# Half of the output product of a hybrid decoder layer in plain fp32 on the raw weight units

## The chip, the cores and the metric

The kernel runs on one Trainium2 chip, as one program on all 8 of its cores. There is no communication between the cores: each computes its own rows of the result and reads all the weights. The metric is device time in microseconds (us) of the slowest core. Fewer is better.

## The reference

One layer of a decoder with two kinds of mixing side by side, on 512 prompt rows and 8 single-token samples, all in fp32:

```
proj = rmsnorm(x) @ w_in                       # 2048 -> u_x (1024), u_gate (1024), u_pool (1024)
xc   = causal_conv(u_x)                        # width 4
h    = rg_lru(xc)                              # gated linear recurrence, 8 heads of 128
y_lru  = h * gelu(u_gate)
y_pool = (pooled(u_pool) @ w_pool) * pool_scale   # causal windows of 2, 4, 8, 16; 4 groups of 256
x  = x + concat(y_lru, y_pool) @ w_out         # 2048 -> 2048
f  = relu(rmsnorm(x) @ w_up)                   # 2048 -> 8192
x  = x + (f * f) @ w_down                      # 8192 -> 2048
y  = rmsnorm(x)
```

The change concerns y_pool and its half of the product with w_out.

## The kernel before

**Tiling.** Each core has 68 rows of its own (T = 68, prompt rows and samples) and, for the recurrence, a longer run of 512 columns ahead of them. Weights are not split over the cores, so every core streams all of them from HBM, 169 units of 128 x 2048 fp32 (1 MB), in the order of the list STREAM. The place of a unit in that list is called w here: w = 0 to 24 are the units of w_in and the one of w_pool (w = 22, which is the only one in WHOLE), w = 25 to 32 the eight of w_out for the pooled half, w = 33 to 40 the eight for the LRU half, w = 41 to 104 those of w_up (four blocks of 16), w = 105 to 168 those of w_down.

**A unit's way.** SyncE loads it into one of ten raw buffers (`raw`, RAW = 10). Four loads of x come ahead of the units, so that unit w takes the buffer that unit w-10 had, and its load waits until PE has used unit w-10 (lines 365 and 378). ScalarE rounds the unit to fp32r into one of three w_hi slots (split_high, line 663), after PE has used unit w-3. VectorE writes the rest, raw - w_hi, over the raw buffer (split_low, line 850). PE then makes three products of the halves in fp32r: high x high, low x high, high x low. In stream_rows (lines 467 to 478) these are 12 matmuls of 512 columns, with the 68 columns of an activation tile as weights and the unit as the moving operand; the last group waits for split_low. The units of WHOLE are not split and are multiplied in plain fp32 (pool_product, line 566).

**Orders written by hand.** PE's order is that of STREAM, with small products put in at named units: the pooling of the rows by window matrices (turn_pool, 16 records, line 562) after unit TURN_POOL_AT = 20, the turning of the gate rows (turn_gate, line 552) after unit 26, the turning of x2 (turn_x2, line 583) after unit 40. ScalarE and VectorE run one loop over w each, first the split of unit w, then whatever has w as its number: POOLED_AFTER = 21 copies the pooled rows out of PSUM, Y_POOL_AFTER = 24 makes y_pool, ROOT_AFTER[7] = 24 is the last head's square root, X2_AFTER = 41 the residual and the halves of x2, R2_AFTER = 47 the second norm. Every engine runs strictly in that order, so a step that waits holds all that stands behind it in the same loop.

**y_pool.** After the w_pool product ScalarE scales the eight 128 x 68 tiles out of PSUM into pool_hi (fp32r, y_pool_high, line 712), and VectorE writes pool_lo, the product less pool_hi (y_pool_low, line 1032). Output unit 24 + m waits for the m-th pool_lo (line 625).

The gpsimd queue loads x_rows and g_final (1.1 MB together) when the last unit of the gate, w = 24, is used.

Of the kernel before, what the change touches and what calls it, by code (L numbers as in the profile page):

```python
# [18 lines left out]
F32 = mybir.dt.float32  # L19
# [70 lines left out]
GATE_AT = [(6, 1), (7, 0), (8, 0), (9, 3), (12, 2), (15, 2), (19, 0), (22, 0)]  # L90
UX_BANK = [0, 1, 5, 0, 1, 0, 1, 0]

WHOLE = [INDEX["wp", 0]]

W_PARTS = 4
TOGETHER = 2
# [12 lines left out]
EVAC_AFTER = [4, 6, 6, 10, 12, 15, 18, 20]  # L109
GATES_AFTER = [8, 9, 11, 11, 14, 17, 21, 24]  # L110
DECAY_AFTER = [8, 9, 11, 11, 14, 17, 21, 24]
ROOT_AFTER = [8, 9, 11, 12, 14, 17, 21, 24]
SCAN_AFTER = [8, 9, 11, 12, 15, 18, 21, 24]

POOL_ROWS_AFTER = 20
TURN_POOL_AT = 20
POOLED_AFTER = 21
Y_POOL_AFTER = 24
GATE_ROWS_AFTER = 27
TURN_GATE_AT = 26  # L120
GELU_AFTER = 29
Y_LRU_AFTER = 32
X2_AFTER = 41
R2_AFTER = 47
RELU_AFTER = [e + 2 for e in UP_END]
F_AFTER = [e + 7 for e in UP_END]
F_TURN_AT = [e + 4 for e in UP_END]
# [16 lines left out]
def build(nc, d):  # L144
    with ExitStack() as ctx:
        def sem(name):
            return ctx.enter_context(nc.semaphore(name))
# [5 lines left out]
        def place(name, shape, dt=F32, offset=None):  # L153
            size = int(np.prod(shape[1:])) * (2 if dt == BF16 else 4)
            size = (size + 31) // 32 * 32
            if offset is None:
                offset = at[0]
                at[0] += size
            placed.append((name, shape, dt, offset))
            return offset + size  # L160
# [11 lines left out]

        after = place("pool_rows", [P, W_LRU], F32, x_at)
        after = place("windows", [P, len(WINDOWS), T], F32, after)
        after = place("pool_hi", [P, HEADS, T], F32R, after)
        after = place("pool_lo", [P, HEADS, T], F32R, after)
        assert after <= x_at + 4 * 6 * COLS
        after = place("pooled", [P, HEADS, T], F32, x_lo_at)
        assert after <= x_lo_at + 4 * 6 * COLS
# [12 lines left out]
        for name in ("xc0", "xc1", "xc2", "t_a0", "t_a1", "t_x"):  # L192
# [33 lines left out]
        b = {name: nc.alloc_sbuf_tensor_at(name, shape, dt, offset=base + off) for name, shape, dt, off in placed}  # L226
        raw, w_hi, x_hi, x_lo, w_rg = b["raw"], b["w_hi"], b["x_hi"], b["x_lo"], b["w_rg"]
        f_hi, f_lo, f_rows = b["f_hi"], b["f_lo"], b["f_rows"]
        lru_hi, lru_lo, pool_hi, pool_lo = b["lru_hi"], b["lru_lo"], b["pool_hi"], b["pool_lo"]
        gate_rows, pool_rows, gate, gelu = b["gate_rows"], b["pool_rows"], b["gate"], b["gelu"]  # L230
        pooled = b["pooled"]
        ext, xc, t_a, t_x = b["ext"], (b["xc0"], b["xc1"], b["xc2"]), (b["t_a0"], b["t_a1"]), b["t_x"]
# [37 lines left out]
        gate_copied, gate_squared, gate_arg, gate_tanh, gate_gelu, y_lru_ready = (  # L270
            sem("gate_copied"), sem("gate_squared"), sem("gate_arg"), sem("gate_tanh"), sem("gate_gelu"), sem("y_lru_ready"))
        lru_hi_ready, lru_lo_ready = sem("lru_hi_ready"), sem("lru_lo_ready")
        lasts_ready, pooled_ready, y_hi_ready, y_lo_ready = (
            sem("lasts_ready"), sem("pooled_ready"), sem("y_hi_ready"), sem("y_lo_ready"))
        x2_ready, x2_t, x2_hi_ready, x2_lo_ready = sem("x2_ready"), sem("x2_t"), sem("x2_hi_ready"), sem("x2_lo_ready")
        sumsq_ready, mean2_ready, root2_ready, r2_ready = (
            sem("sumsq_ready"), sem("mean2_ready"), sem("root2_ready"), sem("r2_ready"))
# [11 lines left out]
        def column(name, c):  # L289
            return vec[:, VEC[name] + c:VEC[name] + c + 1]  # L290
# [175 lines left out]
        def _(pe):  # L466
            def stream_rows(w, high, low, bank, rows, first, last):
# [9 lines left out]
                    mm = pe.matmul(ps[0:rows, bank + c, :], high, wl[:, c * BANK:(c + 1) * BANK], start=False, stop=last)  # L477
                mm.then_inc(unit_used, 1)

            def last_rows(high, low):  # L480

                wh, wl = split_of(LAST)
                for c in range(LAST_PARTS):
                    pe.wait_ge(last_hi, c + 1)
                    pe.matmul(ps[0:T, c, :], high, bank_part(wh, c), start=False, stop=False)
                    pe.matmul(ps[0:T, c, :], low, bank_part(wh, c), start=False, stop=False)
                    pe.wait_ge(last_lo, c + 1)
                    pe.matmul(ps[0:T, c, :], high, bank_part(wl, c), start=False, stop=True).then_inc(last_used, 1)
# [112 lines left out]
            for w, (kind, n) in enumerate(STREAM):  # L601
                for m in range(HEADS):
                    if (w, 0) == GATE_AT[m]:
                        gate_products(m)
                if kind == "ux" and n >= TOGETHER:
                    for r in range(X_UNITS):
                        for m in range(HEADS):
                            if r > 0 and (w, r) == GATE_AT[m]:
                                gate_products(m)
                        if (n, r) == SPREAD_AT:  # L610
                            spread_norm()
                        lru_input(w, n, slice(X_PER * r, X_PER * (r + 1)))
                elif kind in ("ga", "po"):
                    if (kind, n) == ("ga", 0):
                        pe.wait_ge(rstd_ready, 1)
                        pe.wait_ge(ext_ready, 3)
                    project(w, n, 4 if kind == "ga" else 6)
                elif kind == "wp":
                    pool_product(w)
                elif kind == "out":  # L620
                    if n == HEADS:
                        pe.wait_ge(ext_ready, HEADS)
                        pe.wait_ge(tanh_ready, 2 * HEADS)
                    if n >= HEADS:
                        pe.wait_ge(y_lo_ready, n - HEADS + 1)
                    else:
                        pe.wait_ge(lru_lo_ready, 1)
                    y_hi, y_lo = (lru_hi, lru_lo) if n < HEADS else (pool_hi, pool_lo)
                    stream_rows(w, y_hi[:, n % HEADS, :], y_lo[:, n % HEADS, :], 0, T, n == HEADS, w == OUT_END)
                    if w == OUT_END:  # L630
                        turn_x2()
                elif kind == "up":
                    blk, k = divmod(n, KC)
                    if blk == 0:
                        pe.wait_ge(x2_lo_ready, k + 1)
                    if k == 0 and blk >= 2:
                        pe.wait_ge(f_lo_ready, 4 * (blk - 1))
                    stream_rows(w, x2_hi[:, k, :], x2_lo[:, k, :], up_bank(blk), T, k == 0, k == KC - 1)
                elif kind == "down":
                    if n == 0:  # L640
                        pe.wait_ge(f_lo_ready, 4 * (BLOCKS - 1))
                    if n % 4 == 0:
                        pe.wait_ge(f_lo_ready, n // 4 + 1)
                    if w < LAST:
                        stream_rows(w, f_hi[:, n, :], f_lo[:, n, :], 0, T, n == 0, False)
                    else:
                        last_rows(f_hi[:, n, :], f_lo[:, n, :])
                if w == TURN_GATE_AT:
                    turn_gate()
                if w == TURN_POOL_AT:  # L650
                    turn_pool()
                for blk in range(BLOCKS):
                    if w == F_TURN_AT[blk]:
                        turn_f(blk)
# [3 lines left out]
        def _(act):  # L658
# [47 lines left out]
                act.wait_ge(gate_arg, 1)  # L706
                act.activation(gelu[:], gelu[:], ACT.Tanh, scale=SQRT_2_OVER_PI).then_inc(gate_tanh, 1)

            def y_pool_high():
                act.wait_ge(*used(INDEX["wp", 0]))  # L710
                for m in range(HEADS):
                    act.activation(pool_hi[:, m, :], ps[:, 6 + m // 4, m % 4 * T:(m % 4 + 1) * T], ACT.Copy,
                                   scale=column("pool_scale", m)).then_inc(y_hi_ready, 1)

            def x2_high():
                for k in range(KC):
# [54 lines left out]
            for w in range(TOGETHER, LAST):  # L771
# [26 lines left out]
                    act.activation(pooled[:].rearrange("p (b k) t -> p b (k t)", b=2), ps[:, 6:8, 0:4 * T],  # L798
                                   ACT.Copy).then_inc(pooled_ready, 1)
                if w == Y_POOL_AFTER:  # L800
                    y_pool_high()
                if w == GATE_ROWS_AFTER:
                    act.wait_ge(*used(GA_END))
                    for c in range(2):
# [38 lines left out]
        def _(dve):  # L843
# [182 lines left out]
                dve.wait_ge(lru_hi_ready, 1)  # L1026
                dve.tensor_tensor(lru_lo[:], gate[:], lru_hi[:].bitcast(F32), ALU.subtract).then_inc(lru_lo_ready, 1)

            def y_pool_low():
                for m in range(HEADS):  # L1030
                    dve.wait_ge(y_hi_ready, 4 * (m // 4 + 1))
                    dve.scalar_tensor_tensor(out=pool_lo[:, m, :], in0=ps[:, 6 + m // 4, m % 4 * T:(m % 4 + 1) * T],
                                             scalar=column("pool_scale", m), in1=pool_hi[:, m, :].bitcast(F32),
                                             op0=ALU.mult, op1=ALU.subtract).then_inc(y_lo_ready, 1)

            def residual():

                dve.wait_ge(*used(OUT_END))
# [47 lines left out]
            for w in range(TOGETHER, LAST):  # L1086
                if w not in WHOLE:
                    split_low(w)
                if w == TOGETHER:
                    fold_squares(X_UNITS - 1)  # L1090
                    conv_bases()
                if w == MEANS_AFTER:
                    first_means()
                if w == NORM_AFTER:
                    first_norm()
                for m in range(HEADS):
                    if w == EVAC_AFTER[m]:
                        empty_bank(m)
                        convolve(m)
                for m in range(HEADS):  # L1100
                    if w == DECAY_AFTER[m]:
                        decays(m)
                    if w == SCAN_AFTER[m]:
                        recur(m)
                if w == Y_POOL_AFTER:
                    y_pool_low()
                if w == GELU_AFTER:
                    gelu_argument()
                    gelu_of_gate()
                if w == Y_LRU_AFTER:  # L1110
                    lru_output()
                if w == X2_AFTER:
                    residual()
                if w == R2_AFTER:
                    second_norm()
                for blk in range(BLOCKS):
                    if w == F_AFTER[blk]:
                        f_low(blk)
# [150 lines left out]
```

## Time and profile before

| | us |
|---|---|
| median of 3 runs | 640.77 |
| lowest and highest | 637.26, 641.95 |
| profiled execution | 639.93 |
| its span, slowest core (0) | 637.7 |
| spans of all cores | 631.1 to 637.7 |
| PE busy (matmuls) | 586.8 (92%) |
| VectorE busy | 508.5 (80%) |
| ScalarE busy | 425.5 (67%) |
| GpSimd busy | 53.3 (8%) |
| HBM read | 184 MB per core, 290 GB/s over the span |

The busy share is a mean over stages with different limits. PE, the weight loads of PE (PEld), DVE (VectorE), ACT (ScalarE), POOL (GpSimd) and SP (SyncE) are the engines' names in the profile; PE's matmuls overlap, so that the start-to-start time of its groups says more than their duration. PEclk is the clock of TensorE that was granted, 1.00 being 2.4 GHz.

### The profile page before, as it was taken

The numbers are of one execution on the slowest core, as the hardware profiler recorded it, in microseconds if no ns is written. First come the engines' busy times: TensorE is split into PE (matmuls) and PEld (weight loads), VectorE is DVE, ScalarE is ACT, GpSimd is POOL, SyncE is SP. The second block draws the span as 40 slices with busy tenths as digits, with TensorE's granted clock in tenths as the row PEclk, the third lists the DMA queues.
The fourth block names the chain that finished last, engine by engine and source line by source line (L and its number), as shares of the span: only waits on it lengthen the run. The fifth ranks groups of instructions, "written<-read, shape, count | busy, mean of one in ns | idle before, by whom it ended". The sixth has DMA issues, their size and how long they took to land.

```text
span 637.7 us, 6430 instructions; the slowest of 8 cores (631.1 to 637.7 us)
## 1 busy us (share of the span) xinstructions
PE 586.8 (92%) x2504; PEld 358.7 (56%) x2504; DVE 508.5 (80%) x450; ACT 425.5 (67%) x347; POOL 53.3 (8%) x45
## 2 busy tenths in 40 slices
PE   4789798999989998999999999999999999999991
PEld 4567466777765555556556556545544554545450
DVE  5599898888898889888888879778767777777784
ACT  3662597867598758878678677667666666566662
POOL 1230000000210000004003021014000000000003
PEclk7999898999999999999999999999999999999997
DMA  8999832565599999999999999999999999999951
GB/s 132 280 312 356 320 132 67 198 193 160 187 272 297 338 346 343 347 343 315 343 346 344 347 329 332 342 338 344 344 332 331 344 341 348 339 329 345 346 183 35
DMA packets 29981, 185.23 MB, mean 290 GB/s; under 512 B 3295, under 2 KB 3583, under 8 KB 10104
## 3 DMA queue, kind: packets, MB, share of 16 engines
q1 hardware_dynamic: 29408, 183.23, 86.6%
q0 software_dynamic: 544, 1.60, 0.9%
q8 instruction: 20, 0.33, 0.2%
q14 instruction: 9, 0.07, 0.0%
HBM read 184.04 MB, written 0.78 MB: 290 GB/s over the span
## 4 chain that ended last, share of the span: by engine, by line
PE 44%; DMA 30%; DVE 14%; ACT 7%; issue 2%; SPq 1%; ACTq 0%; DVEq 0%
DMA raw<-w_down 28%; PE ps L477 10%; PE ps L472 9%; PE ps L474 9%; PE ps L521 8%; DVE raw_lo L850 7%; ACT w_hi L663 3%; PE ps L498 3%; PE ps L533 2%; DMA raw<-x_cols 2%; PE ps L504 1%; DVE x_lo L1080 1%; DVE raw_lo L1072 1%; SPq L386 1%; DVE rstd L854 1%
## 5 line engine op out<-in xcount | busy, mean ns | idle before, releaser
L850 DVE TENSOR_TENSOR raw_lo<-raw,w_hi 128x2048 fp32r<-128x2048 f32 x165 | 378.5, 2313 | 86.5 <-ACT w_hi L663 86.3
L663 ACT ACTIVATE w_hi<-raw 128x2048 fp32r<-128x2048 f32 x165 | 313.8, 1917 | 121.0 <-DMA raw<-w_down 72.8
L477 PE MATMUL ps<-raw_lo,f_hi 128*68 128x512 f32 x252 | 71.0, 403 | 6.7 <-DVE raw_lo L850 5.9
L472 PE MATMUL ps<-w_hi,f_hi 128*68 128x512 f32 x252 | 69.5, 397 | 1.9 <-ACT w_hi L663 1.5
L472 PE MATMUL ps<-w_hi,x_hi 128*68 128x512 f32 x256 | 69.8, 394 | 1.1 <-ACT w_hi L663 1.1
L477 PE MATMUL ps<-raw_lo,x_hi 128*68 128x512 f32 x256 | 69.5, 393 | 0.5 <-DVE raw_lo L850 0.4
L474 PE MATMUL ps<-w_hi,x_lo 128*68 128x512 f32 x256 | 69.4, 393 | 0.0
L521 PE MATMUL ps<-x_hi,w_hi 128*128 128x512 f32 x128 | 55.0, 430 | 15.6 <-DVE x_lo L1080 12.5
L474 PE MATMUL ps<-w_hi,f_lo 128*68 128x512 f32 x252 | 68.3, 393 | 0.0
L477 PEld LDWEIGHTS ps<-raw_lo,f_hi 128*68 128x68 f32 x252 | 30.9, 138 | 43.3 <-DVE raw_lo L850 29.1
L521 PE MATMUL ps<-x_hi,raw_lo 128*128 128x512 f32 x128 | 52.2, 408 | 0.0
L521 PE MATMUL ps<-x_lo,w_hi 128*128 128x512 f32 x128 | 52.0, 407 | 0.0
L472 PEld LDWEIGHTS ps<-w_hi,f_hi 128*68 128x68 f32 x252 | 33.0, 138 | 30.4 <-ACT w_hi L663 11.2
L477 PEld LDWEIGHTS ps<-raw_lo,x_hi 128*68 128x68 f32 x256 | 34.9, 138 | 25.4 <-DVE raw_lo L850 2.6
L472 PEld LDWEIGHTS ps<-w_hi,x_hi 128*68 128x68 f32 x256 | 34.9, 138 | 24.6 <-DVE x_lo L1045 1.4
L474 PEld LDWEIGHTS ps<-w_hi,x_lo 128*68 128x68 f32 x256 | 35.3, 138 | 23.7
L474 PEld LDWEIGHTS ps<-w_hi,f_lo 128*68 128x68 f32 x252 | 34.7, 138 | 23.4
L455 POOL TENSOR_TENSOR f_rows<-f_rows 68x512 f32<-68x512 f32 x16 | 29.8, 1891 | 194.6 <-ACT f_rows L734 194.6
L521 PEld LDWEIGHTS ps<-x_hi,w_hi 128*128 128x128 f32 x128 | 25.5, 199 | 25.3 <-issue 17.7
L696 ACT ACTIVATE xc<-ext,vec 128x512 f32<-128x512 f32 x8 | 6.5, 816 | 37.5 <-DVE ext L949 37.5
L521 PEld LDWEIGHTS ps<-x_lo,w_hi 128*128 128x128 f32 x128 | 25.3, 198 | 6.5 <-issue 1.4
L521 PEld LDWEIGHTS ps<-x_hi,raw_lo 128*128 128x128 f32 x128 | 25.3, 198 | 5.7
(178 smaller groups left out, 505.1 us busy)
## 6 DMA issues: line engine op xcount, KB each, us to landing
raw<-w_up SPq DMA_DIRECT2D x64, 1024.0 KB, 15.0
raw<-w_down SPq DMA_DIRECT2D x63, 1024.0 KB, 25.8
raw<-w_in SPq DMA_DIRECT2D x16, 1024.0 KB, 13.3
raw<-w_out SPq DMA_DIRECT2D x16, 1024.0 KB, 8.4
raw<-w_ux SPq DMA_DIRECT2D x6, 1024.0 KB, 15.0
raw<-x_cols SPq DMA_DIRECT2D x3, 1024.0 KB, 15.0
raw<-w_ux SPq DMA_DIRECT2D x8, 256.0 KB, 13.2
raw<-x_cols SPq DMA_DIRECT2D x4, 256.0 KB, 9.7
```

The costliest lines, as they stand in the source:

```text
L386: sp.dma_start(bank_part(raw_slot(LOAD_OF["x", 0]), i), bank_part(d["x_cols"][0], i)).then_inc(first_x_in[i], 16)
L455: pool.tensor_tensor(part, part, part, ALU.mult).then_inc(f_squared, 1)
L472: pe.matmul(ps[0:rows, bank + c, :], high, wh[:, c * BANK:(c + 1) * BANK], start=first, stop=False)
L474: pe.matmul(ps[0:rows, bank + c, :], low, wh[:, c * BANK:(c + 1) * BANK], start=False, stop=False)
L477: mm = pe.matmul(ps[0:rows, bank + c, :], high, wl[:, c * BANK:(c + 1) * BANK], start=False, stop=last)
L498: pe.matmul(ps[0:GROWS, bank + c, :], x[:, k, HALO_AT:COLS], wh[:, i, c * BANK:(c + 1) * BANK], start=(k == 0 and x is x_hi), stop=False)
L504: mm = pe.matmul(ps[0:GROWS, bank + c, :], x_hi[:, k, HALO_AT:COLS], wl[:, i, c * BANK:(c + 1) * BANK], start=False, stop=(k == KC - 1))
L521: mm = pe.matmul(ps[:, UX_BANK[m], :], a[:, k, :], x[:, k, :], start=(k == 0 and t == 0), stop=(k == KC - 1 and t == 2))
L533: pe.matmul(ps[:, 2 + g, :], w_rg[:, m, g, :], xc[m % 3][:], start=True, stop=True).then_inc(gate_mm, 1)
L663: act.activation(split_of(w)[0], raw_of(w), ACT.Copy).then_inc(hi_ready, 1)
L696: act.activation(xc[m % 3][:], ext[:, 0:COLS], ACT.Identity, scale=column("conv_w", m), bias=column("conv_b", m)).then_inc(tap_ready, 1)
L850: dve.tensor_tensor(low, raw_of(w), high.bitcast(F32), ALU.subtract).then_inc(lo_ready, 1)
```

## The change

The eight output units of the pooled half (w = 25 to 32) join WHOLE: they are not split. PE multiplies them in plain fp32, four matmuls a unit, with one fp32 tile y_pool in place of pool_hi and pool_lo. VectorE's y_pool_low goes away, ScalarE's y_pool_high becomes scale_pool with an fp32 output. Five steps in the hand-written orders move: the square root of head 7 goes from unit 24 to 25 (behind scale_pool), turn_pool from 20 to 21, the residual and the halves of x2 from 41 to 42, the second norm from 47 to 48. The amount of data loaded is the same.

```diff
-WHOLE = [INDEX["wp", 0]]
+WHOLE = [INDEX["wp", 0]] + [INDEX["out", n] for n in range(HEADS, KC)]
...
-ROOT_AFTER = [8, 9, 11, 12, 14, 17, 21, 24]
+ROOT_AFTER = [8, 9, 11, 12, 14, 17, 21, 25]
...
-TURN_POOL_AT = 20
+TURN_POOL_AT = 21
...
-X2_AFTER = 41
-R2_AFTER = 47
+X2_AFTER = 42
+R2_AFTER = 48
...
-        after = place("pool_hi", [P, HEADS, T], F32R, after)
-        after = place("pool_lo", [P, HEADS, T], F32R, after)
+        after = place("y_pool", [P, HEADS, T], F32, after)
...
+            def stream_whole(w, y, rows, first, last):
+
+                pe.wait_ge(*landed(LOAD_OF["w", w]))
+                for c in range(4):
+                    mm = pe.matmul(ps[0:rows, c, :], y, bank_part(raw_of(w), c), start=first, stop=last)
                 mm.then_inc(unit_used, 1)
...
                     if n >= HEADS:
-                        pe.wait_ge(y_lo_ready, n - HEADS + 1)
+                        pe.wait_ge(y_pool_ready, n - HEADS + 1)
+                        stream_whole(w, y_pool[:, n - HEADS, :], T, n == HEADS, False)
                     else:
                         pe.wait_ge(lru_lo_ready, 1)
-                    y_hi, y_lo = (lru_hi, lru_lo) if n < HEADS else (pool_hi, pool_lo)
-                    stream_rows(w, y_hi[:, n % HEADS, :], y_lo[:, n % HEADS, :], 0, T, n == HEADS, w == OUT_END)
+                        stream_rows(w, lru_hi[:, n, :], lru_lo[:, n, :], 0, T, False, w == OUT_END)
...
-            def y_pool_high():
+            def scale_pool():
                 act.wait_ge(*used(INDEX["wp", 0]))
                 for m in range(HEADS):
-                    act.activation(pool_hi[:, m, :], ps[:, 6 + m // 4, m % 4 * T:(m % 4 + 1) * T], ACT.Copy,
-                                   scale=column("pool_scale", m)).then_inc(y_hi_ready, 1)
+                    act.activation(y_pool[:, m, :], ps[:, 6 + m // 4, m % 4 * T:(m % 4 + 1) * T], ACT.Copy,
+                                   scale=column("pool_scale", m)).then_inc(y_pool_ready, 1)
...
-            def y_pool_low():
-                for m in range(HEADS):
-                    dve.wait_ge(y_hi_ready, 4 * (m // 4 + 1))
-                    dve.scalar_tensor_tensor(out=pool_lo[:, m, :], in0=ps[:, 6 + m // 4, m % 4 * T:(m % 4 + 1) * T],
-                                             scalar=column("pool_scale", m), in1=pool_hi[:, m, :].bitcast(F32),
-                                             op0=ALU.mult, op1=ALU.subtract).then_inc(y_lo_ready, 1)
...
-                if w == Y_POOL_AFTER:
-                    y_pool_low()
```

## Rows read from the trace of the kernel before

**Rows 1.** Spans and mean granted clock of cores
```profile
core 0: 637.7 us, clock 0.977
```

**Rows 2.** Stretches of core 0: length, busy us (instructions) per engine, PEclk, DMA, GB/s
```profile
189.90:215.70 25.80, 24.36 (x112) 14.87 (x112) 22.16 (x21) 19.18 (x16) 1.21 (x3) 1.00 1.00 306
215.70:241.30 25.60, 24.13 (x111) 14.28 (x112) 22.92 (x15) 16.45 (x16) 0.00 (x0) 1.00 1.00 343
241.30:401.00 159.70, 158.56 (x725) 95.74 (x724) 136.10 (x89) 122.56 (x95) 20.14 (x12) 1.00 1.00 339
```

**Rows 3.** The chain that ended last: start, us, what
```profile
401.11 24.43 DMA raw<-w_down
...
590.60 25.29 DMA raw<-w_down
```

**Rows 4.** Groups of instructions: line, engine, tiles, shapes, count | busy us, mean ns | idle before
```profile
L850 DVE TENSOR_TENSOR raw_lo<-raw,w_hi 128x2048 fp32r<-128x2048 f32 x165 | 378.5, 2313 | 86.5 <-ACT w_hi L663 86.3
L663 ACT ACTIVATE w_hi<-raw 128x2048 fp32r<-128x2048 f32 x165 | 313.8, 1917 | 121.0 <-DMA raw<-w_down 72.8
...
L533 PE MATMUL ps<-xc,w_rg 128*128 128x512 f32 x32 | 16.9, 653 | 2.8 <-ACT t_x L673 2.8
```

**Rows 5.** One gate product pair on the chain that ended last: start, us
```profile
76.46 1.72 PE ps L533 x4
```

**Rows 6.** PE in order of time, output stage: start, us, instructions, [idle before]
```profile
187.09 1.09 PE L504 MATMUL ps<-raw_lo,x_hi 128*80 128x512 f32 x4
189.93 1.12 PE L472 MATMUL ps<-w_hi,pool_hi 128*68 128x512 f32 x4 [1.75 <-DVE pool_lo L1032]
...
193.30 1.15 PE L477 MATMUL ps<-raw_lo,pool_hi 128*68 128x512 f32 x4 [1.32 <-DVE raw_lo L850]
...
197.07 1.90 PE L552 MATMUL ps<-ident,gate_rows 80*128 80x68 f32 x16
198.77 1.12 PE L472 MATMUL ps<-w_hi,pool_hi 128*68 128x512 f32 x4
...
201.58 1.09 PE L472 MATMUL ps<-w_hi,pool_hi 128*68 128x512 f32 x4
...
204.35 1.10 PE L472 MATMUL ps<-w_hi,pool_hi 128*68 128x512 f32 x4
...
215.75 1.11 PE L472 MATMUL ps<-w_hi,lru_hi 128*68 128x512 f32 x4
...
218.97 1.09 PE L472 MATMUL ps<-w_hi,lru_hi 128*68 128x512 f32 x4
```

**Rows 7.** Weight loads issued in two stretches, and their us from issue to landing
```profile
L378 SPq DMA_DIRECT2D raw<-w_out x3: 327/328/328, 182.6 to 188.2; - x3
...
DMA to landing us min/median/max: 5.7/7.5/11.4
...
L378 SPq DMA_DIRECT2D raw<-w_up x6: 327/328/328, 244.3 to 259.7; - x6
...
DMA to landing us min/median/max: 8.8/9.3/9.9
```

**Rows 8.** Stretches of 2 us: PEclk, DMA share, GB/s; cores 0, 0 and 2
```profile
182.00:184.00 2.00, 1.00 0.52 193
192.00:194.00 2.00, 1.00 0.89 299
...
190.00:192.00 2.00, 0.50 0.77 197
```

**Rows 9.** ScalarE in order of time around y_pool
```profile
175.82 0.61 ACT L798 ACTIVATE pooled<-ps 128x544 f32<-128x544 f32 x1
...
185.86 1.75 ACT L712 ACTIVATE pool_hi<-ps,vec 128x68 fp32r<-128x68 f32 x8
```

**Rows 10.** ScalarE and PE in order of time around the residual
```profile
239.87 3.43 ACT L718 ACTIVATE x_hi<-ps,vec 128x68 fp32r<-128x68 f32 x16 [4.89 <-PE ps L583]
...
245.25 1.12 PE L472 MATMUL ps<-w_hi,x_hi 128*68 128x512 f32 x4 [0.95 <-ACT w_hi L663]
```

More of the change, by code:

```diff
@@ L228, in build @@
         f_hi, f_lo, f_rows = b["f_hi"], b["f_lo"], b["f_rows"]
-        lru_hi, lru_lo, pool_hi, pool_lo = b["lru_hi"], b["lru_lo"], b["pool_hi"], b["pool_lo"]
+        y_pool, lru_hi, lru_lo = b["y_pool"], b["lru_hi"], b["lru_lo"]
         gate_rows, pool_rows, gate, gelu = b["gate_rows"], b["pool_rows"], b["gate"], b["gelu"]
@@ L272, in build @@
         lru_hi_ready, lru_lo_ready = sem("lru_hi_ready"), sem("lru_lo_ready")
-        lasts_ready, pooled_ready, y_hi_ready, y_lo_ready = (
-            sem("lasts_ready"), sem("pooled_ready"), sem("y_hi_ready"), sem("y_lo_ready"))
+        lasts_ready, pooled_ready, y_pool_ready = sem("lasts_ready"), sem("pooled_ready"), sem("y_pool_ready")
         x2_ready, x2_t, x2_hi_ready, x2_lo_ready = sem("x2_ready"), sem("x2_t"), sem("x2_hi_ready"), sem("x2_lo_ready")
@@ L478, in stream_rows @@
                 mm.then_inc(unit_used, 1)
+            def stream_whole(w, y, rows, first, last):
+                pe.wait_ge(*landed(LOAD_OF["w", w]))
+                for c in range(4):
+                    mm = pe.matmul(ps[0:rows, c, :], y, bank_part(raw_of(w), c), start=first, stop=last)
+                mm.then_inc(unit_used, 1)
             def last_rows(high, low):
@@ L800, in _ @@
                 if w == Y_POOL_AFTER:
-                    y_pool_high()
+                    scale_pool()
                 if w == GATE_ROWS_AFTER:
```

## The prediction

> **What bounds the kernel now.** I read the spans of the cores first: the time is that of core 0, 637.7 us, at a mean granted clock of 0.977, so that TensorE's clock takes little of it [rows 1]. Then the table of stretches. From the first output unit on, the 16 DMA engines are busy for a share of 1.00 in every stretch, at 306, 343 and 339 GB/s, while PE is busy for 94 to 99% of them too [rows 2]. Two engines that are both full don't both set the end, so I read the chain of waits next: from 401.11 us it consists of w_down transfers of some 25 us each, with only a split and a few matmuls in between [rows 3]. A unit of 1 MB (1.05 MB by bytes) takes about 3.1 us at 340 GB/s, a unit on PE 2.77 us (12 matmuls of 0.23; 201.58 to 204.35) [rows 6]. So PE runs ahead of the transfers once its ten buffers are used up, and the end is: the moment at which the transfers last stood still, plus the bytes left, plus a tail: the last of those transfers ends at 590.60 + 25.29 = 615.9, 21.8 us before the span's end. The question for any edit is then whether it changes the moment from which DMA works without a gap, or opens a new gap later. PE's own lateness counts only through the buffers that it gives back (the load of unit w waits for the use of unit w-10).
>
> How much a late release may cost is read from issue to landing. A load issued with almost nothing ahead of it lands after 5.7 us (issued 182.6, in a stretch with DMA at 0.52); loads issued from 244.3 to 259.7 land after 8.8 to 9.9 us, though DMA is at 1.00 [rows 2, 7, 8]. The difference, 8.8 - 5.7 = 3.1 us, is queueing: by so much these releases, the tightest after the output stage, could come later before DMA ran dry.
>
> **The change part by part.** It touches the first eight of the 16 output units (w = 25 to 32).
>
> PE. Out go 8 x 12 fp32r matmuls, in come 8 x 4 plain fp32 ones. The trace has no fp32 matmul of y_pool with 512 columns; the nearest row is the gate product, 128x512 fp32. It has 32 records for 16 matmuls, thus two each, and four records fill 1.72 us on the chain, 0.43 us each [rows 4, 5]. I take that: 4 matmuls x 2 x 0.43 = 3.44 us a unit, against 2.77, so +0.67 a unit and +5.4 us for eight. Low bound of the record: 0.43 as well, for these four follow each other without a pause. High bound: its mean duration of 0.653, as if nothing overlapped, 5.2 us a unit. I stay at 0.43, as the matmul has the same columns and its weight load is narrower (68 against 128).
>
> From this come off PE's stalls of the stage. The last matmuls of unit 24 start at 187.09 and take 4 x 0.23, so PE is free at 188.02; the first output unit starts at 189.93, held by pool_lo: 1.9 us. Its third group of four starts at 193.30 instead of 189.93 + 8 x 0.23 = 191.8, held by the split on VectorE: 1.5 us. The ninth unit starts at 215.75; six units of 2.77 after 198.77 it could be there at 215.4: 0.3 us [rows 6]. None of these has a cause left. y_pool needs one pass of ScalarE, which is done with its first tile near 185.7 (now 185.86 + 1.75/8 with its start-up; copies and splits ahead of it end 1.1 us later, the square root that ran ahead of it, 1.9 us with its table, moves behind) [rows 9]. The whole units need no split. Sum: 5.4 - 1.9 - 1.5 - 0.3 = +1.7 us at the start of unit 33: 188.1 + 8 x 3.44 + 1.7 for turning the gate (197.07 to 198.77) = 217.3 instead of 215.75. Unit 33 itself loses a 0.2 us stall and the difference of the spacings; I put unit 34 at 217.3 + 2.8 = 220.1 instead of 218.97, +1.1 us from there on.
>
> By the Trainium skill ("TensorE: Matmul & The Clock Gate", Back-to-back issue gap) a warm matmul of 512 columns follows the last after 512/2.4 + 2.5 = 215.8 ns, and by its "FP8 and Floating Point Precision" (TensorE Precision Notes) true fp32 takes four passes. That would make 3.45 us of the new unit, which the gate product's row bears out, and 2.59 of the old, which the 2.77 of this trace contradicts; the extra of eight units would be 6.9 us by the page and is 5.4 by the rows.
>
> Buffers. Units 25 to 28 end 2.8, 2.1, 1.4 and 0.8 us earlier (the first at 191.5 instead of 194.3), unit 29 as before, units 30 to 32 0.6, 1.2 and 1.7 later, the rest 1.1 later. The early ones can only fill holes of DMA after 191.5: 0.11 of 2 us on core 0, 0.23 of 2 us on core 2 [rows 8]. That is -0.2 to -0.5 us, and I take -0.2. The high end of this gain is the stretch from 189.9 to 215.7: at 306 instead of 343 GB/s it misses 25.8 x (1 - 306/343) = 2.8 us of transfer. The late ones fall where landing takes 9 us and more.
>
> ScalarE and VectorE lose 8 splits of 1.9 and 2.3 us [rows 4], VectorE also the eight pool_lo. I cost that at nothing: neither engine sets a release there once PE runs on raw units, and DMA covers it. Unit 33 now needs its split 1.9 + 2.3 = 4.2 us after the use of unit 30 (its slot waits for that), and PE gets there 6.9 us later. Gate rows, GELU and the LRU output have over 10 us of free ScalarE and VectorE time.
>
> Moved steps. TURN_POOL_AT 20 to 21 lets unit 21 go ahead of the 16 small matmuls: load 31 leaves 1.7 us earlier, while pooled lands on ScalarE 1.1 us later (175.82 now) [rows 9], while PE does the last gate product (another 1.72 us), so that the pool product follows as before, and with its end comes load 32 at 182.6 as before, which ends the last real hole of DMA (0.52) [rows 7, 8]. The root of head 7 starts after the pool scaling, which makes its scan on VectorE some 3 us later; nobody wants it before unit 33. X2_AFTER 41 to 42 puts the split of unit 42 ahead of the residual. ScalarE has 4.9 idle us there [rows 10]. But the split can start only when unit 39 is used, 2.77 us before the last output unit ends, and takes 1.9 + 2.3 = 4.2, so that VectorE comes to the residual 1.5 us late; the turning of x2 and unit 41 start that much later. In return the stall of unit 42 goes, 0.95 us and a little on VectorE [rows 10]. Net for PE about zero, for the release of unit 41 a lateness of 1.1 + 1.5 = 2.6 us. Its load has 9.9 - 5.7 = 4.2 us to spare, the next one 3.1 with a lateness of 1.1. DMA doesn't run dry. R2_AFTER moves four tiny operations by one unit: nothing.
>
> Sum against the profiled execution: span 637.7 + 0 (PE, splits: hidden behind DMA) - 0.2 (holes filled) = 637.5. Around the span lie 639.9 - 637.7 = 2.2 us, and that execution is 0.8 under the median of the three: 637.5 + 2.2 + 0.8 = 640.5 us.
>
> **The rivals.** A: the forecast, same time within noise. For it: DMA at 1.00 to 401 and on the chain from there on [rows 2, 3]; PE's work from 241.3 on, 128 units x 2.77 = 355 us and 4 us of turning, would end near 600, with the transfers still coming at 615.9.
>
> B, slower: the plain fp32 matmul costs more, and DMA runs dry behind it. Room: 4.2 - 2.6 = 1.6 us at load 51 and 3.1 - 1.1 = 2.0 at load 52. So it decides from 1.6/64 = 0.025 us more per record, 0.455 instead of 0.43. At the mean duration of 0.653 PE would be 64 x 0.223 = 14.3 us later, less 1.6: +12.7 us, 653. At 0.47 it is +1 us; 1% of the time is reached at 0.555. Against it: the gate product's weight load is the wider one, and it does keep to 0.43 [rows 5].
>
> C, faster: the transfers of the output stage go better because they are asked for earlier, and the whole 2.8 us of the slow stretch comes back: 637.7. For it: 306 GB/s at a full share. Against it: the gpsimd queue's x_rows and g_final run there either way. Together with the filled holes of a core like 2, whose clock also falls to 0.50 (1.2 GHz) after PE's wait for pool_lo [rows 8], it makes 3.3 us at most, 0.5%.
>
> D, faster for real: PE sets the end after all, and its 3.7 us of stalls are what counts, with an fp32 unit no dearer than 2.77: 637. The rows of the chain speak against it.
>
> **How the numbers follow.** A 0.78, B 0.09 (half of it under 1%), C 0.09, D 0.02, and 0.02 for none of these. The time is A's, 640.5. The range takes in C below (637.7, less the spread of 2.3 us of the runs) and B at a record of 0.5 us above (64 x 0.07 - 1.6 = +2.9, and spread): 635.5 to 645.5. About 1%, or 6.4 us, is what a measurement of this kernel can tell from no change; only B's upper half and what is unforeseen reach it: faster 0.04, same 0.90, slower 0.06.
>
> **What would show it.** The first output matmul right behind unit 24 at 188.1, with no wait on VectorE; 64 records of the new matmul, 3.44 us from unit to unit; unit 33 near 217.3; the loads issued from 244 to 260 landing after 7 to 9 us and DMA still at 1.00; no split in units 25 to 32; the wait for w_down on ScalarE as long as now or a little shorter. I am wrong if a record takes over 0.455 us, if the DMA share falls under 1.00 after 216, or if landings come as short as 5.7 us there.

## The result, and the profile after

| | before | after |
|---|---|---|
| median, us (runs) | 640.31 (21) | 643.34 (21) |
| lowest and highest, us | 636.11, 682.25 | 638.79, 675.41 |
| profiled execution, us | 639.93 | 646.35 |
| its span, slowest core | 637.7 (core 0) | 644.2 (core 3) |

The ratio of after to before is 1.0044, with a 95% interval of 1.0026 to 1.0063: the changed kernel is slower by 0.44%, 2.8 us. The forecast was no change (640.5 us). Some executions of either kernel are slower than the rest, with the cores of a die at a lower clock (675.41 us is one); the medians here and below are of all executions, the ratios and the counts of cores leave these out.

The new stage itself, core 5 of the changed kernel, PE in order of time (start, us, instructions, [idle before]), against [rows 6]:

```profile
187.22 7.03 PE L482 MATMUL ps<-raw,y_pool 128*68 128x512 f32 x16
194.08 1.90 PE L557 MATMUL ps<-ident,gate_rows 80*128 80x68 f32 x16
195.82 20.77 PE L482 MATMUL ps<-raw,y_pool 128*68 128x512 f32 x48
216.02 1.50 PE L470 MATMUL ps<-w_hi,lru_hi 128*68 128x512 f32 x4
217.36 1.10 PE L472 MATMUL ps<-w_hi,lru_lo 128*68 128x512 f32 x4
218.29 1.09 PE L475 MATMUL ps<-raw_lo,lru_hi 128*68 128x512 f32 x4
219.22 1.09 PE L470 MATMUL ps<-w_hi,lru_hi 128*68 128x512 f32 x4
```

There are 64 records of the new matmul; two units go from 187.22 to 194.08, 3.43 us each. Nothing holds the first one, and y_pool was ready in time; ScalarE wrote it from 184.66 to 186.42:

```profile
184.66 1.76 ACT L717 ACTIVATE y_pool<-ps,vec 128x68 f32<-128x68 f32 x8
```

The stage costs what the sum said: unit 33 starts 28.8 us after the end of unit 24 (216.02 - 187.22), forecast 29.2; the kernel before took 27.7 (215.75 - 188.02).

Then the same core around the residual, PE and below it VectorE, against [rows 10] (columns as before):

```profile
237.68 1.09 PE L475 MATMUL ps<-raw_lo,lru_hi 128*68 128x512 f32 x4
241.06 2.42 PE L588 MATMUL ps<-ident,x 68*128 68x68 f32 x16 [2.29 <-DVE x L1040]
243.23 1.96 PE L470 MATMUL ps<-w_hi,x_hi 128*68 128x512 f32 x4
244.99 1.91 PE L472 MATMUL ps<-w_hi,x_lo 128*68 128x512 f32 x4
246.69 1.86 PE L475 MATMUL ps<-raw_lo,x_hi 128*68 128x512 f32 x4
248.39 1.10 PE L470 MATMUL ps<-w_hi,x_hi 128*68 128x512 f32 x4
```

```profile
238.03 2.29 DVE L855 TENSOR_TENSOR raw_lo<-raw,w_hi 128x2048 fp32r<-128x2048 f32 x1 [0.47 <-ACT w_hi L668]
240.24 2.47 DVE L1040 TENSOR_TENSOR x<-ps,x_rows 68x512 f32<-68x512 f32 x4
```

VectorE does the split of unit 42 first (238.03, L855), and comes to the residual at 240.24. PE waits 2.29 us for it. That wait was forecast. What follows it was not: the groups of four matmuls of unit 41 begin 1.76 and 1.70 us apart, against 0.93 in unit 40, so that the unit takes 5.16 us (243.23 to 248.39) and not 2.77. Its buffer comes back that much later. Four stretches of 2 us of this core, as in [rows 8] but whole (length, busy us and instructions of PE, PEld, DVE, ACT, POOL, then PEclk, DMA share, GB/s), show the clock and then the transfers:

```profile
246.00:248.00 2.00, 2.00 (x7) 1.02 (x6) 1.19 (x1) 0.77 (x1) 0.00 (x0) 0.50 1.02 360
248.00:250.00 2.00, 2.00 (x9) 1.17 (x8) 1.10 (x1) 1.35 (x1) 0.00 (x0) 0.91 0.62 262
250.00:252.00 2.00, 2.00 (x10) 1.23 (x9) 1.40 (x1) 1.13 (x2) 0.00 (x0) 1.00 0.76 172
252.00:254.00 2.00, 2.00 (x11) 1.18 (x10) 1.50 (x2) 1.36 (x1) 0.00 (x0) 1.00 1.02 381
```

TensorE's granted clock is 0.50 (1.2 GHz) in unit 41 and back at 1.00 (2.4 GHz) in unit 42; right behind it the DMA share, the busy share of the 16 DMA engines, falls to 0.62 and 0.76. The next loads, against the second half of [rows 7]:

```profile
L376 SPq DMA_DIRECT2D raw<-w_up x5: 327/328/328, 248.6 to 259.7; - x5
...
DMA to landing us min/median/max: 6.6/7.9/8.9
```

They leave from 248.6 on and the quickest lands after 6.6 us. On this core of the kernel before none of the loads from 242.0 to 260.2 took less than 10.1 us: most of the queueing is gone.

Core 5 is one of the two worst cores. On all eight PE waits 2.29 or 2.30 us and the clock falls to 0.50, but unit 41 takes from 3.89 to 5.17 us, 4.3 in the mean. The lowest DMA share of a stretch of 2 us between 236 and 260 us is 0.62 to 0.86 on five cores and 0.93 to 0.96 on three; in the kernel before it is 0.93 to 0.99. And the kernel before isn't free of the fall: there PE waits 0.87 us for the residual, and on cores 2, 3, 4 and 7 the clock falls behind that wait too, on core 2 like this:

```profile
238.96 2.29 PE L583 MATMUL ps<-ident,x 68*128 68x68 f32 x16 [0.87 <-DVE x L1042]
241.00 1.95 PE L472 MATMUL ps<-w_hi,x_hi 128*68 128x512 f32 x4
242.75 1.79 PE L474 MATMUL ps<-w_hi,x_lo 128*68 128x512 f32 x4
```

DMA doesn't run dry behind it.

There is a second effect of the clock, on other cores. The spans and mean granted clocks of the cores, against [rows 1]:

```profile
core 3: 644.2 us, clock 0.928
core 4: 637.8 us, clock 0.984
core 5: 637.7 us, clock 0.970
```

The slowest core by slices of 16.1 us (PEclk in tenths), its chain that ended last by engine, one of its long stretches with a row of core 5 beside it, and a unit of PE there:

```profile
PEclk7899898999999998888888888899999999999997
...
PE 70%; DMA 14%; DVE 8%; ACT 4%; issue 2%; SPq 1%; ACTq 0%; DVEq 0%
```

```profile
300.00:400.00 100.00, 100.00 (x406) 60.70 (x405) 75.66 (x40) 64.89 (x48) 5.96 (x6) 0.81 1.00 326
...
300.00:400.00 100.00, 100.00 (x470) 61.06 (x469) 85.38 (x48) 73.83 (x56) 13.43 (x8) 1.00 1.00 340
```

```profile
300.59 1.22 PE L470 MATMUL ps<-w_hi,x_hi 128*68 128x512 f32 x4
301.64 1.22 PE L472 MATMUL ps<-w_hi,x_lo 128*68 128x512 f32 x4
302.69 1.22 PE L475 MATMUL ps<-raw_lo,x_hi 128*68 128x512 f32 x4
303.74 1.22 PE L470 MATMUL ps<-w_hi,x_hi 128*68 128x512 f32 x4
```

In slices 16 to 26 the granted clock of cores 0 to 3 is low. In stretches of 1 and 2 us it is 0.50 in unit 41, then 1.00, then 0.81 from about 250 us on cores 0 and 1 and from about 254 us on cores 2 and 3, until it is 1.00 again at 410 to 414 us. At 0.81 a unit on PE takes 3.15 us (300.59 to 303.74), longer than its transfer, 1.05 MB at 340 GB/s = 3.08 us. PE takes the end from DMA: it has 70% of the chain (44% before), and the rate falls from 340 to 326 GB/s. Over 100 us that is 100 x (1 - 326/340) = 4.1 us, and over the whole 160 us some 6.6. Such a long stretch also occurs in kernels without the change, so whether the change brings it had to be tested.

### The profile page after: what moved, and what is told of

It is laid out like the page before. It is cut to its first block, busy times and chain, and to the rows that moved or that the text cites. A ratio compares the mean times of both kernels' runs of the same rounds, so it can differ in the third digit from the quotient of the medians.

```text
span 644.2 us, 6334 instructions; the slowest of 8 cores (635.8 to 644.2 us)
## 1 busy us (share of the span) xinstructions
PE 602.5 (94%) x2472; PEld 371.2 (58%) x2472; DVE 489.6 (76%) x434; ACT 411.9 (64%) x339; POOL 43.2 (7%) x45
## 4 chain that ended last, share of the span: by engine, by line
PE 70%; DMA 14%; DVE 8%; ACT 4%; issue 2%; SPq 1%; ACTq 0%; DVEq 0%
PE ps L475 16%; PE ps L470 16%; PE ps L472 16%; DMA raw<-w_down 12%; PE ps L526 8%; PE ps L482 4%; PE ps L503 3%; DVE raw_lo L855 2%; PE ps L538 2%; DMA raw<-x_cols 2%; PE ps L509 2%; ACT w_hi L668 1%; DVE x_lo L1078 1%; DVE raw_lo L1070 1%; SPq L384 1%
## 5 line engine op out<-in xcount | busy, mean ns | idle before, releaser
L855 DVE TENSOR_TENSOR raw_lo<-raw,w_hi 128x2048 fp32r<-128x2048 f32 x157 | 360.7, 2308 | 105.3 <-ACT w_hi L668 105.1
L668 ACT ACTIVATE w_hi<-raw 128x2048 fp32r<-128x2048 f32 x157 | 299.4, 1915 | 136.6 <-PE ps L475 88.5
L470 PE MATMUL ps<-w_hi,x_hi 128*68 128x512 f32 x256 | 77.1, 428 | 0.0
L472 PE MATMUL ps<-w_hi,x_lo 128*68 128x512 f32 x256 | 76.6, 426 | 0.0
L475 PE MATMUL ps<-raw_lo,x_hi 128*68 128x512 f32 x256 | 76.1, 423 | 0.0
L472 PEld LDWEIGHTS ps<-w_hi,x_lo 128*68 128x68 f32 x256 | 39.5, 154 | 26.7 <-issue 0.8
L475 PEld LDWEIGHTS ps<-raw_lo,x_hi 128*68 128x68 f32 x256 | 39.1, 153 | 26.3
L470 PEld LDWEIGHTS ps<-w_hi,x_hi 128*68 128x68 f32 x256 | 39.1, 154 | 25.6 <-issue 0.4
L475 PEld LDWEIGHTS ps<-raw_lo,f_hi 128*68 128x68 f32 x252 | 33.2, 138 | 31.9 <-DVE raw_lo L855 12.5
L526 PEld LDWEIGHTS ps<-x_hi,w_hi 128*128 128x128 f32 x128 | 25.6, 200 | 25.3 <-issue 16.1
L453 POOL TENSOR_TENSOR f_rows<-f_rows 68x512 f32<-68x512 f32 x16 | 19.5, 1248 | 231.0 <-ACT f_rows L739 231.0
## 6 DMA issues: line engine op xcount, KB each, us to landing
raw<-w_ux SPq DMA_DIRECT2D x8, 256.0 KB, 13.5
```

The costliest lines, as they stand in the source:

```text
L453: pool.tensor_tensor(part, part, part, ALU.mult).then_inc(f_squared, 1)
L470: pe.matmul(ps[0:rows, bank + c, :], high, wh[:, c * BANK:(c + 1) * BANK], start=first, stop=False)
L472: pe.matmul(ps[0:rows, bank + c, :], low, wh[:, c * BANK:(c + 1) * BANK], start=False, stop=False)
L526: mm = pe.matmul(ps[:, UX_BANK[m], :], a[:, k, :], x[:, k, :], start=(k == 0 and t == 0), stop=(k == KC - 1 and t == 2))
L668: act.activation(split_of(w)[0], raw_of(w), ACT.Copy).then_inc(hi_ready, 1)
L855: dve.tensor_tensor(low, raw_of(w), high.bitcast(F32), ALU.subtract).then_inc(lo_ready, 1)
```

## Experiments

The first theory: the price comes from X2_AFTER 41 to 42, through PE's wait for the residual and the granted clock that falls behind it. The rivals: the fp32 stage itself (PE 1.1 us late from unit 34 on), the residual's lateness without any clock, the other moved steps. The expectations below give the theories letters and say in each case what they forecast.

### The changed kernel again, and four ways to place the residual

**a_again** is the changed kernel as it is. **a_x2_41** undoes the residual's move in the changed kernel (and that of the four tiny operations of the second norm):

```diff
-X2_AFTER = 42
-R2_AFTER = 48
+X2_AFTER = 41
+R2_AFTER = 47
```

**b_x2_42** does that move alone in the kernel before:

```diff
-X2_AFTER = 41
+X2_AFTER = 42
```

**a_x2_split** keeps ScalarE's half of the move and undoes VectorE's (the residual goes ahead of the split of unit 42 again):

```diff
+X2_VECTOR_AFTER = 41
...
-                if w == X2_AFTER:
+                if w == X2_VECTOR_AFTER:
                     residual()
```

Expected of a_again:

> The changed kernel once more, beside the others on the same chip. Both theories: 1.003 to 1.007 of the time before. Theory X (the later residual): PE waits 2.3 us for x2 after the output stage, TensorE's clock drops there, and DMA falls to a share of 0.93 to 0.97 in 240 to 260 us. Theory C (the clock): some cores show a granted clock of 0.81 in 260 to 400 us, with units of 3.16 us instead of 2.77, and a smaller DMA rate there; cores of the kernel before don't.

Of a_x2_41:

> The changed kernel with X2_AFTER 41 and R2_AFTER 47 as before; the plain fp32 stage stays. Theory X: PE's wait before the turning of x2 goes back from 2.3 to 0.9 us, DMA is at 0.99 or more from 240 to 260 us, and the time comes within 0.2% of before (ratio 0.999 to 1.002). Theory C: the clock of 0.81 in 260 to 400 us stays, as often as with the changed kernel, and with it a ratio of 1.003 to 1.007. Theory F (the fp32 stage's lateness of 1.1 us alone starves DMA): the DMA share in 240 to 260 us stays under 0.97 and the ratio at 1.003 or more.

Of b_x2_42:

> The kernel before with X2_AFTER 42 alone, the split fp32r stage as it was. Theory X: PE waits about 2.3 us before the turning of x2, the load of unit 51 leaves 1.5 us or more later, DMA dips in 240 to 260 us, ratio 1.001 to 1.004. Theory C: no core at 0.81 beyond what the kernel before shows, ratio 0.998 to 1.001. Theory F: ratio 0.999 to 1.001.

Of a_x2_split:

> The changed kernel with the residual on VectorE ahead of the split of unit 42 again, but ScalarE's split of unit 42 still ahead of its halves of x2. Theory X: no late residual (PE waits 0.9 us), and a shorter stall at unit 42 than with X2_AFTER 41, so a ratio of 0.998 to 1.001. Theory C: the clock of 0.81 stays, 1.003 to 1.007. Theory F: 1.002 or more.

| kernel | us | ratio to before (641.75) | 95% | cores under 0.95 of clock |
|---|---|---|---|---|
| a_again | 645.98 | 1.0043 | 1.0010 to 1.0077 | 40 of 56 |
| b_x2_42 | 645.30 | 1.0036 | 1.0000 to 1.0072 | 30 of 72 |
| a_x2_41 | 640.55 | 0.9985 | 0.9956 to 1.0014 | 8 of 72 |
| a_x2_split | 641.75 | 1.0001 | 0.9973 to 1.0029 | 8 of 80 |
| before | 641.75 | 1 | | 22 of 224 |

The last column counts, over the runs compared, the cores whose mean granted clock is below 0.95, that is, those with a long stretch at 0.81.

In this set the loss goes with the residual's place on VectorE. Both kernels that have it behind the split lose 0.4%, b_x2_42 only just clear of nothing; with the fp32 stage and all else kept, but the residual ahead of the split, the loss is gone. The other move in a_x2_41, the second norm, can't be what matters: b_x2_42 and a_x2_split leave it alone and land on opposite sides. PE's wait, core 5 of b_x2_42 and then core 5 of a_x2_41:

```profile
237.40 2.42 PE L583 MATMUL ps<-ident,x 68*128 68x68 f32 x16 [2.31 <-DVE x L1042]
239.56 1.96 PE L472 MATMUL ps<-w_hi,x_hi 128*68 128x512 f32 x4
```

```profile
235.89 2.17 PE L588 MATMUL ps<-ident,x 68*128 68x68 f32 x16 [0.87 <-DVE x L1040]
237.86 1.13 PE L470 MATMUL ps<-w_hi,x_hi 128*68 128x512 f32 x4
```

After 2.31 us of wait the first group of unit 41 takes 1.96 us, after 0.87 us it takes 1.13. Not everywhere: core 0 of a_x2_41 also waits 0.87 us, and its clock falls too (its first two groups take 1.88 and 1.91). So the shorter wait makes the fall rarer, it doesn't rule it out. Over all traces kept, with nothing put into the wait, the clock fell on all 32 cores profiled with the wait of 2.3 us (four traces) and on 14 of 32 with that of 0.87 us.

The cores that had no long stretch at 0.81 have mean spans of 636.2 us in a_again and 634.6 in the kernel before; those that had it lie at 639 to 641 in all of them. So there are two prices: some 1.6 us on the other cores of the changed kernel, and 4 to 6 us more on those that spend the long stretch at 0.81. In b_x2_42 the high-clock cores are at 634.8, hardly above before: its loss is nearly all of the second kind. Yet in its trace DMA runs dry too, on six of eight cores, the most on core 6, which has a high clock (columns as before):

```profile
240.00:242.00 2.00, 2.00 (x8) 1.13 (x7) 1.25 (x1) 0.75 (x2) 0.00 (x0) 0.69 0.30 119
242.00:244.00 2.00, 2.00 (x10) 1.19 (x9) 1.13 (x2) 1.89 (x1) 0.00 (x0) 1.00 0.46 57
```

That core has the shortest span of its execution (629.9 us). A dry stretch of DMA thus doesn't have to come out at the end in full.

### PE kept at work through the wait

If the clock's fall is the cause and not the residual's lateness, then filling the wait on PE must remove it while the residual stays as late. **a_fill10** adds ten small fp32 matmuls to the changed kernel ahead of the turning of x2. They write PSUM that the turning overwrites; they are extra work that nothing reads:

```diff
             def turn_x2():
                 pe.wait_ge(gate_copied, 1)
+                for _ in range(10):
+                    pe.matmul(ps[:, 7, 0:P], ident[:], ident[:], start=True, stop=True)
```

**a_x2_41_fill4**, **b_fill4** and **a_x2_split_fill4** are a_x2_41, the kernel before and a_x2_split with four of them (`range(4)`), enough for the 0.87 us.

> The changed kernel with ten small fp32 matmuls (128 columns, a result that is overwritten) on PE between the last output unit and the turning of x2, so that PE works through most of its 2.4 us wait there; the residual comes as late as in the changed kernel. Theory C2 (the long wait lets TensorE's clock fall, and after it comes back some cores run at 0.81 to 400 us): no core falls to 0.50 in 238 to 248 us, unit 41 takes 2.8 us instead of 4 to 5, cores with a mean clock under 0.95 become as rare as with X2_AFTER 41 (about 1 in 10), ratio 0.999 to 1.003. Theory X2 (the 1.4 us by which the residual is late is enough by itself): ratio 1.003 to 1.005 as with the changed kernel, whatever the clock does.

> The plain fp32 stage with X2_AFTER 41 and R2_AFTER 47, and four of the small matmuls in PE's 0.9 us wait. Theory C2: the falls to 0.50 in unit 41 that five of 16 cores or so had go, fewer cores under 0.95, ratio 0.994 to 0.999. Theory X2: as without them, 0.998 to 1.000.

> The kernel before with the four small matmuls ahead of the turning of x2. Theory C2: 0.996 to 1.000, and fewer cores under 0.95 than the kernel before beside it. Theory X2: 0.999 to 1.001.

> The changed kernel with VectorE's residual ahead of the split of unit 42, ScalarE's halves of x2 behind it, and the four small matmuls. Theory C2: 0.994 to 0.999. Theory X2: 0.999 to 1.001, as without them.

| kernel | us | ratio to before (645.93) | 95% | cores under 0.95 |
|---|---|---|---|---|
| a_fill10 | 646.35 | 1.0019 | 0.9989 to 1.0049 | 0 of 80 |
| a_x2_41_fill4 | 645.63 | 1.0003 | 0.9979 to 1.0026 | 0 of 72 |
| b_fill4 | 645.68 | 0.9997 | 0.9968 to 1.0025 | 0 of 80 |
| a_x2_split_fill4 | 646.28 | 1.0011 | 0.9981 to 1.0040 | 0 of 72 |
| before | 645.93 | 1 | | 2 of 248 |

On the time this settled nothing: on this chip, another one than in the first set, the kernel before hardly ever had a core below 0.95, and the changed kernel was not run beside the others. No filler made the kernel before, or the changed one with the residual put back, measurably faster; the 0.994 to 0.999 expected of the two with the residual put back was missed. The traces did show the clock: with ten or four small matmuls in the wait, no core of these four kernels fell below 1.00 from 236 to 260 us. So the comparison was made again with the changed kernel beside it.

### The same with the changed kernel beside it

This set ran on the chip of the first. **a_third** is the changed kernel, **a_fill10_again** the same edit as a_fill10, **a_x2_41_again** as a_x2_41, and **b_x2_42_fill10** is b_x2_42 with the ten matmuls.

> The changed kernel, on the same chip as the filled one this time. 1.002 to 1.007. Theory C2: its unit 41 runs at a clock of 0.50 on every core, and more of its cores have a mean clock under 0.95 than those of the kernel before.

> The changed kernel with the ten small matmuls in PE's wait, beside the changed kernel itself. Theory C2: 0.3 to 0.5% below the changed kernel, within 0.2% of the kernel before, no core under 0.95, and DMA at 0.99 or more from 235 to 260 us though the residual is as late. Theory X2 (the lateness of the residual by itself): as slow as the changed kernel.

> The kernel before with X2_AFTER 42 and the ten small matmuls. Theory C2: 0.999 to 1.002, no core under 0.95. Theory X2: 1.003 to 1.005 as without the matmuls.

> The plain fp32 stage with X2_AFTER 41 and R2_AFTER 47, once more, now beside the changed kernel on one chip. Both theories: 0.3 to 0.6% below the changed kernel, 0.997 to 1.001 of the kernel before.

| kernel | us | ratio to before (640.15) | 95% | cores under 0.95 | mean span of a core |
|---|---|---|---|---|---|
| a_third | 641.78 | 1.0035 | 1.0013 to 1.0057 | 0 of 80 | 635.8 |
| a_fill10_again | 640.26 | 1.0006 | 0.9984 to 1.0027 | 0 of 96 | 634.7 |
| b_x2_42_fill10 | 640.08 | 0.9993 | 0.9970 to 1.0016 | 0 of 88 | 633.5 |
| a_x2_41_again | 640.98 | 1.0023 | 1.0002 to 1.0043 | 2 of 96 | 635.3 |
| before | 640.15 | 1 | | 0 of 256 | 633.8 |

PE on core 5 of a_fill10_again, around the residual:

```profile
238.18 1.09 PE L475 MATMUL ps<-raw_lo,lru_hi 128*68 128x512 f32 x4
239.11 2.39 PE L587 MATMUL ps<-ident 128*128 128x128 f32 x20
241.48 2.26 PE L590 MATMUL ps<-ident,x 68*128 68x68 f32 x16
243.55 1.13 PE L470 MATMUL ps<-w_hi,x_hi 128*68 128x512 f32 x4
```

The turning begins 3.30 us after the last group of unit 40 (238.18 to 241.48), against 3.38 (237.68 to 241.06) in the changed kernel: the residual is as late as there. But unit 41 now runs at full speed (1.13 us for its first group; it was 1.96). The stretch from 236 to 260 us, cores 0 and 4 of a_third, then the same cores of a_fill10_again (columns as above):

```profile
236.00:260.00 24.00, 21.98 (x93) 13.49 (x94) 19.85 (x27) 16.35 (x23) 0.00 (x0) 0.86 0.93 305
...
236.00:260.00 24.00, 23.03 (x97) 14.13 (x98) 19.55 (x28) 17.32 (x25) 0.00 (x0) 0.86 0.91 297
```

```profile
236.00:260.00 24.00, 23.60 (x119) 14.79 (x118) 20.64 (x33) 19.20 (x27) 0.00 (x0) 1.00 1.00 344
...
236.00:260.00 24.00, 23.61 (x122) 15.21 (x121) 21.42 (x28) 16.77 (x25) 0.00 (x0) 1.00 1.01 343
```

With the filler the clock is 1.00 and DMA at 1.00 and 1.01. Over the eight cores the mean rate of this stretch is 313 GB/s in a_third, 340 in a_fill10_again and 341.5 in the first trace of the kernel before (core 0 of it has 344). So the residual's lateness by itself doesn't make DMA run dry; the clock's fall on top of it does: all eight cores of a_third have a stretch of 2 us with a DMA share of 0.27 to 0.81, and none of a_fill10_again has one under 0.93.

What that costs in time is less sharp. No core of a_third had the long stretch at 0.81, and it still loses 0.35%. The missing transfer is 24 x (1 - 313/341) = 2.0 us, and the mean span of a core is 2.0 us longer (635.8 against 633.8). But the filler brings back nearly all of the transfer and only 1.1 us of the mean span, with some 0.5 us of uncertainty by the scatter of the executions; the intervals of the two ratios just overlap (1.0013 to 1.0027). Where the other 0.9 us are is not shown. b_x2_42_fill10 doesn't help here: the loss of b_x2_42 in the first set was nearly all of the long stretch at 0.81, which this set doesn't have even without a filler, so its 0.9993 proves nothing about the filler.

a_x2_41_again missed what was expected of it: 1.0023, where it had been 0.9985 in the first set and 0.997 to 1.001 was forecast. The intervals of the two sets overlap (1.0002 to 1.0014). Its DMA rate is back (338.6 GB/s), but its mean span is only 0.5 us under that of a_third, no more than the uncertainty. The versions of the changed kernel without the late residual or with the filler have the ratios 0.9985, 1.0001, 1.0003, 1.0011, 1.0006, 1.0019 and 1.0023: the fp32 stage itself costs between nothing and 0.2%, which these runs can't tell apart.

## Why the prediction was wrong

**Right.** The record of the plain fp32 matmul: 0.43 us each, 3.43 us a unit (forecast 3.44), 64 of them. The three stalls of the stage fell away, and unit 33 came 1.1 us later than before (28.8 against 27.7) where 1.5 were forecast; unit 34 starts 32.0 us after the end of unit 24 (219.22 - 187.22), before 30.95 (218.97 - 188.02), +1.05 where the sum said +1.1. No gain from ScalarE's and VectorE's missing splits shows, as costed. The stretch of the output stage did not come back to 343 GB/s: core 5 has 295 from 189.9 to 215.7, and 302 there in the kernel before, so rival C (the whole 2.8 us back) is out. Rival B, a dearer fp32 record, is out as a price, but DMA ran dry in the place that it named.

**Wrong: "the release of unit 41 is late by 1.1 + 1.5 = 2.6 us" and so "DMA doesn't run dry".** The 1.5 us of lateness of VectorE are right: PE waits 2.29 us where it waited 0.87. (The forecast also took off PE's stall at unit 42; it falls away, but it lies behind the use of unit 41 and helps neither that release nor the clock.) What was left out is what a wait on PE does to the work behind it. Unit 41 took 3.89 to 5.17 us and not 2.77, so 1.1 to 2.4 more. Its release was thus late by 1.1 + 1.5 + 1.1 = 3.7 us on the best core and 5.0 on core 5, against the 4.2 of room. Unit 42 is used up on core 5 of the changed kernel 13.5 us after the last group of unit 40 began (237.68 to 251.18); on the same core of the kernel before it took 11.05 us (235.01 to 246.06):

```profile
235.01 1.09 PE L477 MATMUL ps<-raw_lo,lru_hi 128*68 128x512 f32 x4
236.97 2.17 PE L583 MATMUL ps<-ident,x 68*128 68x68 f32 x16 [0.87 <-DVE x L1042]
238.94 1.13 PE L472 MATMUL ps<-w_hi,x_hi 128*68 128x512 f32 x4
...
246.06 1.09 PE L472 MATMUL ps<-w_hi,x_hi 128*68 128x512 f32 x4
```

That is 2.45 + 1.1 = 3.55 us late, against 3.1 of room. DMA ran dry (0.62 and 0.76 in two stretches of 2 us), which is one of the prediction's own signs of being wrong; the shortest landing there was 6.6 us, not yet the 5.7 of the other sign. The rows for this step stood ahead of the prediction: in [rows 8] core 2 has PEclk 0.50 behind its wait for pool_lo, and the prediction named it, but only as something that the removed wait would give back. The new wait, of about the same length (2.29 us on PE against 2.18), was costed as if the clock stayed.

By the Trainium skill ("TensorE: Matmul & The Clock Gate", HAM oscillation) a thin kernel's gaps between bursts of matmuls put the array back to half rate, and it pays each time for the way up again. The traces agree here for a gap of 2.29 us: on core 5 the granted clock is 0.50 in unit 41 and 1.00 in unit 42.

**Also mis-sized: the room of 4.2 and 3.1 us.** It was read on core 0 alone, from the shortest and the longest of six landings, and no row says that the longest belongs to load 51. On cores 6 and 1 of the kernel before the quickest load issued between 243 and 262 us lands after 7.5 and 8.0 us, which leaves 1.8 and 2.3 us by the same reckoning. And b_x2_42, which lacks the 1.1 us of the fp32 stage, stays under 4.2 us (1.5 + 1.2 to 1.5 + 2.4) and runs dry all the same. The clock's fall alone does fit into the room: on cores 2, 3, 4 and 7 of the kernel before unit 41 takes 1.4 to 1.6 us more as well, and no stretch of 2 us has a DMA share under 0.96 there.

**The end.** The prediction let the end follow the moment from which DMA works without a gap. The runs bear that out only in part: of the 2.0 us on the mean span of the third set, 1.1 went with the filler and 0.5 with the residual put back, each with an uncertainty of about 0.5.

**Not foreseen: a second price.** On the cores with a long stretch at 0.81 the span is 4 to 6 us longer, and PE takes the end from DMA, with a unit at 3.15 us against 3.08 us of transfer. In the first set such cores are many in the kernels with the late residual (40 of 56, 30 of 72) and few in those without (8 of 72, 8 of 80); in the other two sets there are next to none, and a_third, the same kernel on the same chip as a_again, has none of 80. The fall to 0.50 goes ahead of it: in the traces of the changed kernel and of the first set all 20 cores at 0.81 had fallen to 0.50 in unit 41 before, and of the 7 cores that hadn't fallen none went to 0.81. But 13 others fell and stayed at 1.00 afterwards, and no filler was run where the long stretch is common. What sets it off stays open, and with it how much of the 0.44% is the first price and how much the second. Nor was it tried to run the move of the pooling's turning or of head 7's square root alone; a_x2_41 has both and loses nothing in one set, 0.23% in the other.

The range of 635.5 to 645.5 us held the time, by its width for rival B and not by the mechanism. The bound of 1% was not reached by a change of 0.44%.

## What to carry to other kernels

A wait that a reordering puts ahead of TensorE costs its own length and then the slow matmuls behind it: look in the trace of before for the granted clock after a wait of that length, and add the difference of the unit's duration to every buffer release that follows. Compare the sum with the queueing that the transfers have in hand there (the landing time less the shortest one); once that is used up, DMA stands still, and some of that shows at the end of a kernel bound by DMA. Take the landing times of every core: the room on one was not that of the others. Where the late operation can't come sooner, a few matmuls that nobody reads, run through the wait, kept the clock and DMA up on every core profiled here, and gave back about 1.1 of 2.0 us.

## What the runs showed of the hardware

A wait of 2.3 us with 16 small matmuls behind it was followed by a granted clock of 0.50 on all 32 cores of four traces, and in the changed kernel it was back at 1.00 between 2 and 5 us after unit 41 had begun. After 0.87 us of the same wait 14 of 32 cores fell, four of them in the kernel before. Twenty records of filler (2.39 us) in place of the long wait, in three traces, and eight in the short one, in three others, left the clock at 1.00 on all 48 cores.

The granted clock has a further value, 0.81, held for some 160 us (about 250 to 414) on cores 0 to 3 while core 5 had 1.00 from 300 to 400 us under the same work. By the Trainium skill ("TensorE: Matmul & The Clock Gate", Seeing it yourself) a peak-current limiter takes a whole die to 13/16 of the clock once three of its cores run dense matmuls, for as long as the load lasts. The trace agrees with the ratio (13/16 = 0.81) and, in the changed kernel's profile, with the die; in a_x2_41 only cores 0 and 1 of their die are at 0.81. It doesn't agree with when: all eight cores run the same matmuls to the end, and the die comes back to 1.00 at 410 to 414 us.
